# Second block: final norm one row block ahead, softmax and index relu in their PSUM banks, rotations in a ring of four, five banks ahead of the index

### Which function is being tuned?

```python
x1 = rms_norm(h1, final_norm_w)             # end of the first block ("final1", norm "f")
h  = rms_norm(x1, g_mix)                    # norm "g" of the second block
mem_kv = rms_norm(mem, g_mem) @ w_mem_kv    # tiles km, vm
q, k, v, qi, ki, wi, conv_in, qc, gate_pre = split_cols(h @ w_in, PROJ_SIZES_2)
q, k, qi, ki = (partial_rope(t, cos, sin) for t in (q, k, qi, ki))
rel   = relu(einsum('bqhd,bsd->bqhs', qi_b, ki))             # 8 index heads
score = where(causal, einsum('bqh,bqhs->bqs', wi_b, rel) * idx_scale, -inf)
_, sel = top_k(score, 64)                                    # per query
p = softmax(where(valid, logits * att_scale, -inf))          # over the picked keys
y_att = einsum('bqgrk,bqkgd->bqgrd', p, v_sel)
y_mem = softmax(qc @ km * att_scale) @ vm
merged = gates[0]*(y_att @ w_att_out) + gates[1]*(y_conv @ w_conv_out) + gates[2]*(y_mem @ w_mem_out)
```

### Which lines change?

`final1` of the next row block stands ahead of the high and low parts of this one, and norm "f" leaves its factor in bank 5, not in SBUF. The index's relu and the softmax's penalty and exp are written in place into their PSUM banks; the scale reads the bank and writes `prob` in SBUF. So a bank is released by a later stage than before: an index bank by VectorE's sum (`ix_v`), a logits bank by the scale. The ring of unrotated tiles grows from 2 to 4, and a rotation is put 7 ticks after its tile is read, not 4. The tiles of km, vm and the first two slabs of the second block go round five banks instead of three, and a transpose stands one tick later.

```diff
-        if kind in ("q2", "qi", "k", "ki") and len(ropes) >= 2 and ropes[len(ropes) - 2] not in made:
+        if kind in ("q2", "qi", "k", "ki") and len(ropes) >= 4 and ropes[len(ropes) - 4] not in made:
             flush()
...
-            later(("rotate", kind, arg))
+            later(("rotate", kind, arg), 7)
...
-            later(("turn_v",))
+            later(("turn_v",), 7)
         elif kind == "vm" and arg == 1:
-            later(("turn_vm",))
+            later(("turn_vm",), 10)
...
         norm_finish("f")
+        put("final1", 0)
         for k in range(KD):
-            put("final1", k)
+            if k + 1 < KD:
+                put("final1", k + 1)
             norm_tile("g", k, ticks=50)
             yield
...
         put("a_scale", kind, r, e, n)
+        yield
         yield
         yield
         put("a_turn", kind, r, e, n)
...
-    main_banks[:] = [0, 1, 2]
+    main_banks[:] = [0, 1, 2, 3, 4]
     put("second_start")
...
-    run(22, hook=lambda: norm_finish("g"))
+    run(2, hook=lambda: norm_finish("g"))
+    main_banks[:] = [0, 1, 2]
+    run(20)
...
-        rraw = place("rraw", [P, 2, T2], F, cur)
+        rraw = place("rraw", [P, 4, T2], F, cur)
...
-        relu = place("relu", [P, 4, T2], F, cur)
-        prob = relu
+        prob = place("prob", [P, 4, T2], F, cur)
...
-                 "f": (T2, None, ACC, D, rstd, STAT, "n2"), ...
+                 "f": (T2, None, ACC, D, banks[5], STAT, "n2"), ...
...
# TensorE, index: the bank is free
-                        pe.wait_ge(*at("ix_a", "index", (8 * n + q - 4) // 8, (q + 4) % 8))
+                        pe.wait_ge(*at("ix_v", "index", (8 * n + q - 4) // 8, (q + 4) % 8))
...
# TensorE, logits: the bank is free
-                        pe.wait_ge(*(at("max_v", "a_max", *old, back=1) if old[0] == "s" else at("exp_a", "a_exp", *old)))
+                        pe.wait_ge(*at("scale_v", "a_scale", *old))
...
# ScalarE
-                    fn(relu[:, q % 4, 0:(n + 1) * P], banks[3 + q % 4][:, 0:(n + 1) * P], ACT.Relu).then_inc(S["ix_a"])
+                    logits = banks[3 + q % 4][:, 0:(n + 1) * P]
+                    fn(logits, logits, ACT.Relu).then_inc(S["ix_a"])
...
-                    engine.activation(pr, pr if name == "s" else banks[3 + n][:, 0:width], ACT.Exp, ...
+                    engine.activation(lg, lg, ACT.Exp, bias=soft[:, i, 1:2],
...
# VectorE
-                    stt(H2[k], H2[k], vcol("final1", k), rstd[:, 0:T2], MUL, MUL).then_inc(S["final1"])
+                    stt(H2[k], H2[k], vcol("final1", k), banks[5][:, 0:T2], MUL, MUL).then_inc(S["final1"])
...
-                    o, r = sco[:, n, 0:(n + 1) * P], relu[:, q % 4, 0:(n + 1) * P]
+                    o, r = sco[:, n, 0:(n + 1) * P], banks[3 + q % 4][:, 0:(n + 1) * P]
...
-                        engine.tensor_tensor_reduce(prob[:, i, 0:width], lg, pen[:, n, 0:width], 1.0, -3.0e38, ADD, MAX, mx
+                        engine.tensor_tensor_reduce(lg, lg, pen[:, n, 0:width], 1.0, -3.0e38, ADD, MAX, mx
...
-                    ts(prob[:, i, 0:width], prob[:, i, 0:width], soft[:, i, 3:4], MUL).then_inc(S["scale_v"])
+                    if units.index(a) >= 4:
+                        v.wait_ge(*at("turn_p", "a_turn", *units[units.index(a) - 4]))
+                    ts(prob[:, i, 0:width], banks[3 + n][:, 0:width], soft[:, i, 3:4], MUL).then_inc(S["scale_v"])
```

More of the change, by code:

```diff
@@ L945, in build_program @@
                  "s1": (T1, None, ACC, 4 * P, rg, STAT, "s0"), "n2": (T1F, "norm2", ACC, D, rstd, STAT, "s1"),
-                 "f": (T2, None, ACC, D, rstd, STAT, "n2"), "m": (T2, "g_mem", MACC, D, mem_rstd, 6, None),
+                 "f": (T2, None, ACC, D, banks[5], STAT, "n2"), "m": (T2, "g_mem", MACC, D, mem_rstd, 6, None),
                  "g": (T2, "g_mix", ACC, D, rstd, 6, "f"), "h": (T2, "g_ffn", ACC, D, rstd, STAT, "g"),
@@ L1245, in tensor_program @@
                     name, arg = a
-                    r = rope_turn[name, arg] % 2
+                    r = rope_turn[name, arg] % 4
                     pe.wait_ge(*evicted(name, arg))
@@ L1288, in tensor_program @@
                     if u < 2:
-                        pe.wait_ge(*at("ix_a", "index", NB - 1, IDX_HEADS - 1))
+                        pe.wait_ge(*at("ix_v", "index", NB - 1, IDX_HEADS - 1))
                     else:
                         old = units[u - 2]
-                        pe.wait_ge(*(at("max_v", "a_max", *old, back=1) if old[0] == "s" else at("exp_a", "a_exp", *old)))
+                        pe.wait_ge(*at("scale_v", "a_scale", *old))
                     if name == "s":
@@ L1571, in scalar_program @@
                     act.wait_ge(*at("ix_p", *stage))
-                    if 8 * n + q >= 4:
-                        act.wait_ge(*at("ix_v", "index", (8 * n + q - 4) // 8, (q + 4) % 8))
-                    fn(relu[:, q % 4, 0:(n + 1) * P], banks[3 + q % 4][:, 0:(n + 1) * P], ACT.Relu).then_inc(S["ix_a"])
+                    logits = banks[3 + q % 4][:, 0:(n + 1) * P]
+                    fn(logits, logits, ACT.Relu).then_inc(S["ix_a"])
                 elif kind == "a_exp":
@@ L1577, in scalar_program @@
                     width, i, u = unit_parts(*a)[3], 2 * e + n, units.index(a)
-                    pr = prob[:, i, 0:width]
+                    lg = banks[3 + n][:, 0:width]
                     act.wait_ge(*at("max_v", "a_max", *a))
                     if u >= 4:
-                        act.wait_ge(*at("turn_p", "a_turn", *units[u - 4]))
-                    engine.activation(pr, pr if name == "s" else banks[3 + n][:, 0:width], ACT.Exp, bias=soft[:, i, 1:2],
+                        act.wait_ge(*at("scale_v", "a_scale", *units[u - 4]))
+                    engine.activation(lg, lg, ACT.Exp, bias=soft[:, i, 1:2],
                                       scale=64 ** -0.5, accum_out=soft[:, i, 2:3]).then_inc(S["exp_a"])
@@ L1839, in vector_program @@
                     v.wait_ge(*at("fin", "fin", "f"))
-                    stt(H2[k], H2[k], vcol("final1", k), rstd[:, 0:T2], MUL, MUL).then_inc(S["final1"])
+                    stt(H2[k], H2[k], vcol("final1", k), banks[5][:, 0:T2], MUL, MUL).then_inc(S["final1"])
                 elif kind == "rotate":
                     name, arg = a
-                    o, r = rope_to(name, arg), rope_turn[name, arg] % 2
+                    o, r = rope_to(name, arg), rope_turn[name, arg] % 4
                     v.wait_ge(*evicted(name, arg))
@@ L1847, in vector_program @@
                     v.wait_ge(*at("rot_p", *stage))
+                    if rope_turn[name, arg]:
+                        v.wait_ge(*at("rot_v", "rotate", *rope_nth[rope_turn[name, arg] - 1]))
                     tt(rtmp[:], banks[STAT][:, 0:T2], con2_("sin_i" if name in ("qi", "ki") else "sin_a", T2), MUL
@@ L1884, in vector_program @@
                     v.wait_ge(*at("log_p", "a_logits", *a))
-                    if u >= 4:
-                        v.wait_ge(*at("turn_p", "a_turn", *units[u - 4]))
                     if name == "s":
                         v.wait_ge(*at("pen_g", "penalty", n))
-                        engine.tensor_tensor_reduce(prob[:, i, 0:width], lg, pen[:, n, 0:width], 1.0, -3.0e38, ADD, MAX, mx
+                        engine.tensor_tensor_reduce(lg, lg, pen[:, n, 0:width], 1.0, -3.0e38, ADD, MAX, mx
                                                     ).then_inc(S["max_v"])
@@ L2067, in rope_read @@
             turn = rope_turn[kind, arg]
-            if turn >= 2:
-                v.wait_ge(*at("rot_v", "rotate", *rope_nth[turn - 2]))
-            tt(rraw[:, turn % 2, :], bank, factor, MUL).then_inc(S["evict"])
+            if turn >= 4:
+                v.wait_ge(*at("rot_v", "rotate", *rope_nth[turn - 4]))
+            tt(rraw[:, turn % 4, :], bank, factor, MUL).then_inc(S["evict"])
         def gpsimd_program(engine):
```

### What did one profiled run look like?

How to read it: one execution, slowest core, us unless ns; L and a number is a source line. 1 busy time by engine, 2 the same in 40 slices (tenths; PEclk the granted TensorE clock), 3 DMA queues, 4 the chain that set the end, 5 groups by cost and what they waited for, 6 DMA issues and landing times.

```text
span 1026.5 us, 18056 instructions
## 1 busy us (share of the span) xinstructions
PE 945.8 (92%) x7286; PEld 898.1 (87%) x7286; DVE 606.0 (59%) x1305; ACT 543.4 (53%) x926; POOL 497.2 (48%) x250
## 2 busy tenths in 40 slices
PE   4779999997879899999999978989999999999996
PEld 3779999996777699999999967878889999999996
DVE  5868778757776665666651258764434656666211
ACT  5446565644454458666655553434554576666432
POOL 3000000002000038888878665745556978888881
PEclk9889999988898899999999989999999999999998
DMA  9332323232222236655455834634436656564531
GB/s 305 103 124 82 124 83 123 84 123 67 97 84 83 82 127 210 199 177 193 163 177 167 199 95 111 165 83 123 125 84 198 206 170 202 170 202 159 185 112 42
DMA packets 169426, 143.88 MB, mean 140 GB/s; under 512 B 15232, under 2 KB 167040, under 8 KB 169344
## 3 DMA queue, kind: packets, MB, share of 16 engines
q1 hardware_dynamic: 167840, 140.41, 44.6%
q10 hardware_dynamic: 1504, 2.33, 0.7%
HBM read 141.68 MB, written 1.05 MB: 139 GB/s over the span
## 4 chain that ended last, share of the span: by engine, by line
PE 66%; DVE 14%; issue 11%; ACT 7%; POOL 1%; DMA 0%; ACTq 0%; DVEq 0%; SPq 0%; POOLq 0%
PE bank L1078 64%; ACT w_high L1333 2%; DVE w_low L1601 2%; ACT L1333 2%; DVE hg_k L1664 1%; DVE sco L1607 1%; DVE H L1607 1%; DVE relu L1604 1%; POOL m_Y L2111 1%; DVE XL L1607 1%; POOL m_CBT L2105 1%; DVE m_dt L1607 0%; PE bank L1311 0%; ACT XH L1333 0%; DMA H<-in_hT 0%
## 5 line engine op out<-in xcount | busy, mean ns | idle before, releaser
L2091 POOL TENSOR_TENSOR w_low<-w_raw,w_high 128x1024 fp32r<-128x1024 f32 (+2 forms) x204 | 469.2, 2323 | 166.7 <-ACT w_high L1333 166.4
L1078 PE MATMUL bank<-XH,w_high 128*128 128x256 f32 (+3 forms) x1480 | 442.8, 299 | 15.1 <-ACT XH L1333 9.0
L1078 PE MATMUL bank<-XH,w_low 128*128 128x256 f32 (+3 forms) x1480 | 426.8, 288 | 2.9 <-DVE w_low L1601 2.9
L1078 PE MATMUL bank<-XL,w_high 128*128 128x256 f32 (+3 forms) x1480 | 426.5, 288 | 1.0 <-DVE XL L1607 0.9
L1333 ACT ACTIVATE w_high<-w_raw 128x1024 fp32r<-128x1024 f32 (+4 forms) x274 | 266.6, 1014 | 95.1 <-PE bank L1078 93.3
L1078 PEld LDWEIGHTS bank<-XH,w_high 128*128 128x128 f32 (+1 forms) x1480 | 285.3, 193 | 26.3 <-ACT w_high L1333 9.0
L1078 PEld LDWEIGHTS bank<-XH,w_low 128*128 128x128 f32 (+1 forms) x1480 | 285.0, 193 | 3.7 <-DVE w_low L1601 3.2
L1078 PEld LDWEIGHTS bank<-XL,w_high 128*128 128x128 f32 (+1 forms) x1480 | 284.8, 192 | 3.9 <-DVE XL L1607 2.3
L2105 POOL TENSOR_SCALAR_AFFINE_SELECT m_CBT<-m_CBT 128x128 f32<-128x128 f32 (+1 forms) x6 | 5.3, 917 | 218.5 <-DVE m_CBT L1781 218.5
L1607 DVE SCALAR_TENSOR_TENSOR ff_cv<-bank,vec,ff_cv 128x256 f32<-128x256 f32 (+2 forms) x176 | 85.0, 483 | 41.9 <-ACT ff_cv L1333 38.4
L1601 DVE TENSOR_TENSOR w_low<-w_raw,w_high 128x1024 fp32r<-128x1024 f32 (+1 forms) x70 | 81.8, 1190 | 34.2 <-ACT w_high L1333 34.2
(11 more groups left out here) (276 smaller groups left out, 1359.8 us busy)
## 6 DMA issues: line engine op xcount, KB each, us to landing
w_raw<-in_w_in SPq DMA_DIRECT2D x26, 1024.0 KB, 5.2
w_raw<-in_ffn_w_up SPq DMA_DIRECT2D x22, 1024.0 KB, 5.0
w_raw<-in_w_up SPq DMA_DIRECT2D x22, 1024.0 KB, 5.0
w_raw<-in_w_in SPq DMA_DIRECT2D x39, 512.0 KB, 5.1
w_raw<-in_w_out SPq DMA_DIRECT2D x8, 1024.0 KB, 4.9
w_raw<-in_ffn_w_down SPq DMA_DIRECT2D x8, 1024.0 KB, 4.9
w_raw<-in_w_down SPq DMA_DIRECT2D x8, 1024.0 KB, 5.2
w_raw<-in_w_o SPq DMA_DIRECT2D x4, 1024.0 KB, 5.3
```

The lines of the kernel that those rows point to most:

```text
L1078: return engine.matmul(o, lhsT, rhs, start=start, stop=stop, skip_group_check=True)
L2091: engine.tensor_tensor(w_low[n % NSPLIT][:, c], raw[n % NRAW][:, c], w_high[n % NSPLIT][:, c].bitcast(F), SUB).then_inc(S["low_pool"])
```

### What were the times without the change?

| what | us |
|---|---|
| median of 3 runs | 1027.45 |
| the profiled execution | 1028.23, its span 1026.5 |
| busy over the span: TensorE, VectorE, ScalarE, GpSimd | 945.8, 606.0, 543.4, 497.2 |
| GpSimd's low parts (x204) | 469.2, 2.32 each |
| TensorE waiting at the transposes (line 1311) for VectorE's scale (line 1604), 570 to 740 us | 5.3 in 6 waits, the longest 2.2 |

### Faster or slower?

Faster: a run takes 0.95% less time than it did.

| kernel | median us | range | runs | ratio to before |
|---|---|---|---|---|
| before | 1026.64 | 1023.55 to 1028.89 | 10 | |
| the change | 1018.1 | 1011.64 to 1022.91 | 10 | 0.9905, 95% interval 0.9881 to 0.993 |

The change is faster by 8.5 us, about half of the 16 us that were forecast, and inside the range of 1003 to 1021 us. Its executions spread wider than those of before (11.3 against 5.3 us), and time and mean granted clock go together: 1011.64 us had 0.974 and the three from 1013.28 to 1013.82 us had 0.972, while 1020.39 and 1022.91 us had 0.960 and 0.958. The profiled execution took 1020.04 us (span 1018.3, clock 0.962), so its trace shows one of the longer ones; none of the fastest was traced.

A forecast was written before the change was run, and what follows sets the result against it. The prediction took TensorE to be held up by short chains through VectorE, some 39 us lost. Its terms 7 + 3 + 6 = 16 us off 1027.45 gave 1011 us, with 1003 to 1021 us expected.

The forecast's parts named there:

- the norm's chain: Between the blocks: serial 1.9 us per row block becomes 0.95 us with scaling one block ahead; seven blocks give about 7 us.
- the index sums and the scales: Index and softmax: long operations on SBUF alone get shorter, 3 us from the sums and 6 us from the scales.
- the gap between the blocks gain alone: Upper end of the range, 1021 us: only the stretch between the blocks gets faster.
- The pace of a row block: Final norm between the blocks: VectorE's two operations set it, estimated at 0.95 us a block.
- three long index sums: Index: each loses 2 us, of which TensorE should get half, 3 us in all.
- four softmax scales: Softmax, on the chain before transposes at which TensorE waits: each loses 1.5 us, 6 us in all.
- long operations wait for GpSimd: Index sums and softmax scales on SBUF alone: 2.42 and 1.91 us against 0.36; operations with a bank operand avoid it.
- the clock might come back at the lower end: Lower end of the range, 1003 us: the granted clock recovers as well.
- the clock's share of the lost time: TensorE, 580 to 740 us: some 39 us lost by waits and the clock falling with them, 0.79 from 590 us.
- banks released later would make it slower: Index and logits banks released by VectorE: some 20 releases cost TensorE 0.5 us each beyond the gain, 1032 us; slower 0.07.

The follow-up runs named there:

- bank half: Against the kernel before: only index relu and softmax in their PSUM banks and the transpose one tick later; 1021.25 us, ratio 0.9955.
- norm's half: Against the kernel before: final norm one block ahead, factor in bank 5, five banks, ring of four, later rotations and transposes; relu and softmax in SBUF; 1022.54 us, 0.9978.

### Why was the prediction right in its direction and half wrong in its size?

**The main cause of the outcome.** The change gains in two places: in the norm's chain between the blocks, whose stage (from VectorE's first scaling to its first unrotated tile) is 6.4 us shorter in the trace, and in the index and the softmax, whose operations lost their long executions in the PSUM banks (4.8 us with this half of the change alone). It loses part of that in the index: TensorE stands 1.75 us for the last sum of the rotation of the index key (tile kiT), the granted clock falls from 1.00 to 0.50 as it starts again, and the index stage runs 20.09 us at half clock instead of 16.53 us at the full one. With the second operand of that sum, and of the other rotations' sums, left in its PSUM bank, the wait falls to 0.4 us, the clock holds, the index stage takes 12.8 us and the kernel 1008.1 us, against 1020.31 us for the change in the same set of runs. Not all of those 12.2 us are the clock's, since the other rotations get shorter as well: between the two traces the index stage gives 7.3 us, the rotations ahead of it 1.5 and the stretch behind it 2.7. With the index only started three ticks later this wait went, another of 1.4 us came, and the kernel took 1014.48 us.

**The sum as a whole: about half, in both halves.** Forecast were 7 us for the norm's chain and 9 for the index sums and the scales. Each half built alone gave 3.5 and 4.8 us, together 8.3, next to the 8.5 of the whole. The bank half fell short by the size of its terms, with the full clock through the index; the norm's half by what came behind it. The time came out near the upper end of the range, where the forecast had the gap between the blocks gain alone; that it lies inside the range owes something to luck.

**That the norm's chain would give about 7 us: right in the trace, not kept.** From the first scaling to the first unrotated tile the stage went from 22.68 to 16.30 us. The pace of a row block was put at 0.95 us and is 1.25 (four blocks from 580.85 to 585.86 us, with one reading of a kmT tile among them), since VectorE's low parts XL, whose inputs are in SBUF, take up to 0.87 us there and 0.48 at their shortest. The eight blocks went from 15.9 to 10.2 us and what follows them from 6.7 to 6.1; in the shorter stage TensorE got through 118 matmuls where it had done 100, with five banks to fill. But the gain wasn't kept: with this half of the change alone the kernel was 3.5 us faster (ratio 0.9978, interval 0.995 to 1.0006), with the same wait for kiT and 6.8 us at half clock behind it.

**That three long index sums would give 3 us: they gave 1.9 with the bank half alone, and nothing in the whole.** The sums over 256 columns, two of the three long ones among them, fell from 1035 to 482 ns in the mean, yet the stage grew by 3.6 us. With the bank half alone, where TensorE doesn't wait for kiT and the clock is full, the stage takes 14.6 us, 1.9 less than before. So the gain is there, and the wait and the clock behind it took it back.

**That four softmax scales would give 6 us: right in kind, too large in size.** The 20 scales take 0.35 to 0.49 us where the longest took 2.5. Behind the index the trace of the bank half alone is 2.8 us shorter than that of before; next to the half between the blocks, the softmax in its banks and the transpose one tick later gave 4.9 us. Some of either may be the clock's: behind the index the first pair differs by two stretches of low clock (3.4 us each) as well, the second by one.

**That long operations wait for GpSimd and a bank operand avoids it: right, and applied too narrowly.** The trace of before shows both halves of it. While two low parts ran, from 608.40 to 613.33 us, an operation that reads a bank took 0.41 us; the next, with SBUF operands alone, took 2.18 us and ended 0.28 us after the second low part:

```profile
608.40 4.93 POOL L2091 TENSOR_TENSOR w_low<-w_raw,w_high 128x1024 fp32r<-128x1024 f32 x2 [4.78 <-ACT w_high L1333]
...
610.99 0.41 DVE L1601 TENSOR_TENSOR rraw<-bank,rstd 128x256 f32<-128x256 f32 x1
611.43 2.18 DVE L1601 TENSOR_TENSOR kiT<-rraw,con 128x256 f32<-128x256 f32 x1
```

Over that whole execution none of the 397 VectorE operations on 128x256 with a bank among their operands took over 0.49 us, though 327 of them overlapped a low part. Of the 108 without a bank, 26 took over 1 us: each overlapped a low part and ended 0.15 to 0.29 us after the end of one; the 36 that overlapped no GpSimd instruction took at most 0.49 us. Not all that overlap a low part are held up: the max and replace steps of the top 64, with SBUF operands alone, took 0.41 to 0.43 us inside one (655.95 to 657.88 us).

The narrow application is the step that failed, beside the size of the bank terms. It was said of the index sums and scales that the diff moves, and the sum was made of the waits that go. The rotations have the same kind of operation, with all inputs in SBUF, and they stand right in front of the index. Before, the long execution for kiT was its first step (2.18 us at 611.43 us), while TensorE had other matmuls; after, with everything earlier and GpSimd's low parts at other moments, it was the last (2.01 us), and the matmul that needs kiT was next in TensorE's order. The sum itself took 2.01 us in the change and 0.43 us with one operand in a bank, both while a low part ran.

**That the clock might come back at the lower end: the wrong sign in the traces.** In the stretch of the change the time at half clock was 13.6 us before and 23.9 us in both traces of the change. The forecast took the clock's share of the lost time as something to win, and had no term for a new wait that lowers it again. An estimate from these figures: 10.3 us more at half the pace cost at most 5.2 us. In the executions where the mean clock was highest (0.972 to 0.974) the change took 1011.64 to 1013.82 us, next to the 1011 forecast; they were not traced, so what kept the clock up in them is not shown.

**That banks released later would make it slower: not in the change, but once beside it.** No wait of TensorE for an index sum is listed in the change, and with the bank half alone the kernel took 1021.25 us, 4.8 us less than before. With the index three ticks later the wait does come: 1.4 us for an index sum that had to release its bank, behind two long rotation steps (1.78 and 2.13 us).

### What carries over to other kernels?

When operations are freed from waiting for GpSimd, go through all VectorE operations with their inputs in SBUF on the way to the next matmul, not only those that were long in the trace: the same low part can hit another one once the times shift (here the first step for kiT, 2.18 us, before and its last, 2.01 us, after the change). And price a wait of TensorE by what the trace shows behind it: here 1.75 us of standing was followed by 23.9 us at half clock in one kernel and by 6.8 us in two others, and keeping one operand of the rotations' sums in its bank (1020.31 to 1008.1 us) was worth more than the whole change (1026.64 to 1018.1 us).

### What was not expected of the hardware?

The low clock lasted very differently behind waits of like length: 3.4 us at a time in the kernel before, 6.8 us behind the wait for kiT with the index relu in SBUF (two kernels), 23.9 us behind the same wait with it in banks (both traces), though TensorE was busy all through and no wait of it is listed there. With the index later it was 6.8 us again, with the relu in banks, but late in the index. What decides how long it lasts stays open. Nor does every stand bring it: in the change itself TensorE stood 2.2 us, until 668.5 us, for the copy of a transpose (tile PT), longer than for kiT, and the clock stayed at 1.00. And in the kernel with the bank half alone it was busy 2.98 of the 5 us from 635 us, and the clock stayed at 1.00:

```profile
635.00:640.00 5.00, 2.98 (x26) 2.78 (x25) 4.88 (x10) 0.08 (x1) 3.19 (x2) 1.00 0.08 6
```
